# Token shift of a time-mixing layer: by GpSimd arithmetic on two loads, or by an accumulating DMA of pre-scaled rows

### Which function is being tuned?

```python
def rwkv7_mix(p, shift_prev, s0, mu, ...):
    prev = jnp.concatenate([shift_prev[:, None, :], p[:, :-1]], axis=1)
    ps = p + (prev - p) * mu                  # token shift, 1664 columns
    r, k, v, wl, al = jnp.split(ps, ...)      # 512, 512, 512, 64, 64
    w = -softplus(-(w0 + tanh(wl) @ w2)) - 0.5
    a = sigmoid(a0 + al @ a2)
    ...                                       # per-head state recurrence, group norm
    return y, p[:, -1], s_new                 # the last row of p, unmixed, is an output

def even_mix(x, ...):
    p = x @ w_in                              # 1024 -> 4224 columns
    pA, zA, pB, zB = jnp.split(p, ...)
    yA, shift_new, s_new = rwkv7_mix(pA, ...)
    ...
# layer 1, per window: the new cache is the old one moved up by 8 rows, with the new keys and values behind it
new_buf = jnp.stack([kcat, vcat], axis=2)[:, Wb + T - keep:]
```

### What was edited?

The projection, which holds each tile of `p` in PSUM, now writes two versions of the 1664 shift columns: `p mu` and `p - p mu`. VectorE makes both, for even and odd tiles; the stage ring becomes three pairs for these tiles. The first version goes to a new DRAM array `p_b`, the second to `p_pad`. The time mixing loads a tile of `p_pad` and then adds the rows of `p_b`, one row earlier, into it by a DMA with `accum_op=add` that GpSimd issues. One ring of 6 tiles (`rkv`, and 3 for the low-rank columns) replaces `cur`, `prv` and `V`. The unmixed last rows are put together in the outputs by two small accumulating DMAs. The cache copy becomes 21 pieces, one every six tiles from the second chunk on, issued by ScalarE.

```diff
 def project_in(...)
-    NB = 6
+    NB, BESIDE = 6, 6
+    NM = NB // 2
+    slots = lambda n: (n % NM, NM + n % NM) if n < n_mix else (n % NB,)
...
             for n, (c, (lo, rows, dsts)) in enumerate(work):
+                if n >= ends[0] and (n - ends[0]) % BESIDE == 0 and (n - ends[0]) // BESIDE < len(also):
+                    eng.wait_ge(s["tile_done"], n)
+                    also[(n - ends[0]) // BESIDE](eng)
+                if n < n_mix:
+                    if parity == 0:
+                        halves(n, c, rows)
+                    continue
...
-                if also is not None and n == ends[0] + 1 - (ends[0] + 1 + parity) % 2:
-                    also(eng)
...
+            def halves(n, c, rows):
+                cw, (a, b) = width(n), slots(n)
+                dve.wait_ge(s["tile_done"], n + 1)
+                dve.wait_ge(s[f"mu{c % SLOTS}"], 16 * (c // SLOTS + 1))
+                for i, count in zip(slots(n), before[n]):
+                    if count:
+                        dve.wait_ge(s[f"stored{i}"], count)
+                m = min(cw, mix["mu"].shape[1] - c * cw)
+                p, now, then = ps[n % NB][0:rows, 0:m], stage[0:rows, a, 0:m], stage[0:rows, b, 0:m]
+                if m < cw:
+                    nc.vector.tensor_copy(stage[0:rows, a, m:cw], ps[n % NB][0:rows, m:cw])
+                nc.vector.tensor_tensor(then, p, mu_b[0:rows, c % SLOTS, 0:m], ALU.mult).then_inc(s["mix_in"], 1)
+                dve.wait_ge(s["mix_in"], n + 1)
+                nc.vector.tensor_tensor(now, p, then, ALU.subtract).then_inc(s["mix_out"], 1)
...
 def time_mix(...)
-        V_RING, BD_RING, PEND_RING, BONUS_RING = 6, 3, 3, 5
-        cur, prv = sb("cur", [P, SLOTS, NCH, 3, GW]), sb("prv", [P, SLOTS, NCH, 3, GW])
-        V = sb("V", [P, V_RING, AW])
+        IN_RING, LORA_RING, BD_RING, PEND_RING, BONUS_RING = 6, 3, 3, 3, 5
+        rkv = sb("rkv", [P, IN_RING, NCH, 3, GW])
...
             def load(t):
-                if t >= SLOTS:
-                    sp.wait_ge(s["kp"], t - SLOTS + 1)
-                    sp.wait_ge(s["r_nat"], t - SLOTS + 1)
-                    sp.wait_ge(s["shifted"], t - SLOTS + 1)
+                if t >= LORA_RING:
+                    sp.wait_ge(*shifted(t - LORA_RING))
+                    sp.wait_ge(s["lora_T"], t - LORA_RING + 1)
+                if t >= IN_RING:
+                    sp.wait_ge(s["gated"], t - IN_RING + 1)
+                for dst, src in places(t, p_s if t == NPT else p_pad[PAD + t * P:PAD + (t + 1) * P]):
+                    sp.dma_start(dst, src).then_inc(s[f"loaded{t % LORA_RING}"], 16)
...
             def shift(t):
-                b = t % SLOTS
-                pool.wait_ge(s[f"loaded{b}"], 16 * LOADS * (t // SLOTS + 1))
-                x, c = [a[:, b].rearrange("p c a n -> p c (a n)") for a in (prv, cur)]
-                xl, cl = lprv[:, b, :], lcur[:, b, :]
-                g.tensor_tensor(xl, xl, cl, ALU.subtract)
-                do(g.tensor_tensor(x, x, c, ALU.subtract))
-                g.tensor_tensor(xl, xl, mu_l[:], ALU.mult)
-                do(g.tensor_tensor(x, x, each(mu_b[:], NCH), ALU.mult))
-                g.tensor_tensor(xl, xl, cl, ALU.add)
...
-                g.tensor_tensor(by_chunk(V[:, t % V_RING, :]), x[:, :, 2 * GW:], c[:, :, 2 * GW:], ALU.add)
-                g.tensor_tensor(x[:, :, 0:2 * GW], x[:, :, 0:2 * GW], c[:, :, 0:2 * GW], ALU.add).then_inc(s["shifted"], 1)
+                pool.wait_ge(s[f"loaded{t % LORA_RING}"], 16 * LOADS * (t // LORA_RING + 1))
+                if t == NPT:
+                    pool.wait_ge(s["first_out"], 16)
+                for dst, src in places(t, p_sp if t == NPT else p_b[PAD - 1 + t * P:PAD - 1 + (t + 1) * P]):
+                    pool.dma_start(dst, src, accum_op=ALU.add).then_inc(s[f"shifted{t % LORA_RING}"], 16)
...
             for t in range(STEPS):
+                if has(t + 3):
+                    shift(t + 3)
                 if has(t + 1):
                     keys(t + 1)
                 if has(t - 2):
                     finish_a(t - 2)
-                if has(t + 3):
-                    shift(t + 3)
                 if has(t - 2):
                     finish(t - 2)
...
         def shift_caches():
             for w, cache in zip(WINDOWS, caches):
+                n = -(-(w - DT) // P)
+                for lo in range(0, w - DT, -(-(w - DT) // n)):
+                    hi = min(w - DT, lo + -(-(w - DT) // n))
+                    yield lambda eng, ...: eng.dma_start(o[f"kv{w}_sample"][lo:hi]..., cache[DT + lo:DT + hi]...)
```

More of the change, by code:

```diff
@@ L94, in _, with project_in @@
                         sp.sem_clear(sem)
-def project_in(nc, ph, x_high, x_low, chunks, kept, x_source=None, ident=None, pad_rows=(), few=None, beside=None):
-    NB = 6
+def project_in(nc, ph, x_high, x_low, chunks, kept, x_source=None, ident=None, pad_rows=(), few=None, beside=(), mix=None):
+    NB, BESIDE = 6, 6
+    NM = NB // 2
     CW = max(w.shape[1] for w, _ in chunks)
@@ L111, in project_in, with out_sem @@
     thin_at = {c: n for n, (c, tile) in enumerate(work) if tile[0] is None}
+    n_mix = sum(len(t) for _, t in chunks[:len(mix["dsts"])]) if mix else 0
+    slots = lambda n: (n % NM, NM + n % NM) if n < n_mix else (n % NB,)
+    def out_sem(n):
+        return ("mix_out", n + 1) if n < n_mix else ("odd_out" if n % 2 else "even_out", len(range(n, n_mix - 1, -2)))
     width = lambda n: P if work[n][1][0] is None else chunks[work[n][0]][0].shape[1]
@@ L120, in project_in @@
             x_in = ctx.enter_context(nc.sbuf_tensor(f"{ph}_x_in", [P, SLOTS, KD, P], FP32))
+        if mix:
+            mu_b = ctx.enter_context(nc.sbuf_tensor(f"{ph}_mu", [P, SLOTS, CW], FP32))
         ps = [ctx.enter_context(nc.psum_tensor(f"{ph}_ps{i}", [P, 512], FP32)) for i in range(NB)]
         s = Sems(nc, ctx, ph, "one ident_zero ident w_high w0_high w0_low w_split tile_done even_out odd_out "
-                              "x_high x_split x_loaded0 x_loaded1 " + " ".join(f"stored{i}" for i in range(NB)), kept)
+                              "mu0 mu1 mix_in mix_out x_high x_split x_loaded0 x_loaded1 " + " ".join(f"stored{i}" for i in range(NB)), kept)
         block = ctx.enter_context(nc.Block())
@@ L185, in _ @@
                 if n >= NB:
-                    pe.wait_ge(s["odd_out" if n % 2 else "even_out"], (n - NB) // 2 + 1)
+                    done, count = out_sem(n - NB)
+                    pe.wait_ge(s[done], count)
                 if lo is None:
@@ L201, in project_in @@
         for n, (c, (lo, rows, dsts)) in enumerate(work):
-            before.append(stores[n % NB])
-            stores[n % NB] += 16 * len(dsts)
+            before.append([stores[i] for i in slots(n)])
+            for i, d in zip(slots(n), (dsts, mix["dsts"][c][n - (ends[c] - len(chunks[c][1]))] if n < n_mix else ())):
+                stores[i] += 16 * len(d)
         def first_w(j):
@@ L208, in first_w, with copy_out @@
             return wc[:, 0, ks, 0:cw], w_high[:, 0, ks, 0:cw], w_low[:, 0, ks, 0:cw]
-        def copy_out(eng, copy, parity, out_sem, split, split_w, also=None):
+        def copy_out(eng, copy, parity, out_sem, split, split_w, also=(), halves=None):
             if x_source is not None:
@@ L221, in copy_out @@
                 eng.wait_ge(s["tile_done"], n + 1)
-                if before[n]:
-                    eng.wait_ge(s[f"stored{n % NB}"], before[n])
+                for i, count in zip(slots(n), before[n]):
+                    if count:
+                        eng.wait_ge(s[f"stored{i}"], count)
                 copy(stage[0:rows, n % NB, 0:cw], ps[n % NB][0:rows, 0:cw]).then_inc(out_sem, 1)
-                if also is not None and n == ends[0] + 1 - (ends[0] + 1 + parity) % 2:
-                    also(eng)
         @block.vector
@@ L242, in low_w @@
                 dve.sem_inc(s["w_split"], 1)
-            copy_out(dve, nc.vector.tensor_copy, 0, s["even_out"], low_part, low_w)
+            def halves(n, c, rows):
+                cw, (a, b) = width(n), slots(n)
+                dve.wait_ge(s["tile_done"], n + 1)
+                dve.wait_ge(s[f"mu{c % SLOTS}"], 16 * (c // SLOTS + 1))
+                for i, count in zip(slots(n), before[n]):
+                    if count:
+                        dve.wait_ge(s[f"stored{i}"], count)
[6 more added lines that the diff above has]
+                nc.vector.tensor_tensor(now, p, then, ALU.subtract).then_inc(s["mix_out"], 1)
+            copy_out(dve, nc.vector.tensor_copy, 0, s["even_out"], low_part, low_w, halves=halves)
         @block.scalar
@@ L266, in load_x, with load_mu @@
                     .then_inc(s[f"x_loaded{t % SLOTS}"], 16)
+            def load_mu(c):
+                if c >= SLOTS:
+                    sp.wait_ge(s["mix_out"], ends[c - SLOTS])
+                cw = chunks[c][0].shape[1]
+                mu_c = mix["mu"][:, c * cw:min((c + 1) * cw, mix["mu"].shape[1])]
```

(85 more changed lines are left out.)

46 lines of the change are left out of this document (23 added, 23 removed).

### What did one profiled run look like?

One profiled execution on the slowest core, in us unless ns is written; L12 is line 12 of the kernel. 1 busy time (PEld: TensorE's weight loads), 2 busy tenths in 40 slices (PEclk: granted clock), 3 DMA queues, 4 the chain that ended last, 5 costly groups with the idle time before them and its releaser, 6 DMA issues. The chain is left out here.

```text
span 2352.0 us, 49478 instructions; the slowest of 8 cores (2319.8 to 2352.0 us)
## 1 busy us (share of the span) xinstructions
PE 1860.0 (79%) x22061; PEld 1579.0 (67%) x22061; DVE 837.0 (36%) x1463; ACT 412.3 (18%) x873; POOL 889.0 (38%) x487
## 2 busy tenths in 40 slices
PE   4959999999998378787878789078867999964354
PEld 4959999999998267676767678034436777753221
DVE  3200000000000367778887876235541000032224
ACT  2200000000000133333333233012211000032210
POOL 3101111111320555657575653446643556400102
PEclk8979999999999589898989899589988999987677
DMA  6692222111211412121212110464503333237511
GB/s 182 155 174 92 70 69 69 63 63 62 82 64 54 110 31 61 41 65 41 65 40 65 37 41 13 128 239 161 153 21 135 113 109 116 76 123 181 169 68 73
DMA packets 112795, 215.98 MB, mean 92 GB/s; under 512 B 14508, under 2 KB 64356, under 8 KB 112408
## 3 DMA queue, kind: packets, MB, share of 16 engines
q1 hardware_dynamic: 102224, 160.35, 23.7%
q0 software_dynamic: 10112, 41.53, 5.4%
q10 hardware_dynamic: 248, 10.94, 2.5%
HBM read 161.94 MB, written 69.26 MB: 98 GB/s over the span
## 5 line engine op out<-in xcount | busy, mean ns | idle before, releaser
L196 PE MATMUL ei_ps<-ei_w_high,x_high 128*128 128x336 f32 (+4 forms) x1616 | 495.9, 307 | 55.1 <-DVE ei_stage L225 23.8
L196 PE MATMUL ei_ps<-ei_w_high,x_low 128*128 128x336 f32 (+4 forms) x1616 | 495.9, 307 | 0.0
L196 PE MATMUL ei_ps<-ei_w_low,x_high 128*128 128x336 f32 (+4 forms) x1616 | 495.6, 307 | 0.0
L196 PEld LDWEIGHTS ei_ps<-ei_w_high,x_high 128*128 128x128 f32 (+2 forms) x1616 | 298.4, 185 | 58.0 <-issue 35.6
L196 PEld LDWEIGHTS ei_ps<-ei_w_low,x_high 128*128 128x128 f32 (+2 forms) x1616 | 298.7, 185 | 1.8
L196 PEld LDWEIGHTS ei_ps<-ei_w_high,x_low 128*128 128x128 f32 (+2 forms) x1616 | 297.8, 184 | 1.8
L225 DVE COPY ei_stage<-ei_ps 128x336 f32<-128x336 f32 (+4 forms) x101 | 48.4, 479 | 614.2 <-PE ei_ps L196 559.2
L161 POOL TENSOR_TENSOR ei_w_high<-ei_w,ei_one 128x2688 fp32r<-128x2688 f32 (+1 forms) x13 | 54.2, 4167 | 539.1 <-PE ei_ps L196 529.6
L1164 PE MATMUL eo_b<-eo_w,eo_yT 128*128 128x512 f32 (+1 forms) x352 | 165.5, 631 | 8.8 <-ACT eo_yT L1279 8.8
L225 ACT COPY ei_stage<-ei_ps 128x336 f32<-128x336 f32 (+4 forms) x101 | 42.2, 418 | 623.4 <-PE ei_ps L196 571.9
L196 PE MATMUL oi_ps<-oi_w_high,x_high 128*128 128x512 f32 (+1 forms) x352 | 141.9, 403 | 6.1 <-POOL oi_w_low L164 6.1
(11 more groups left out here) (269 smaller groups left out, 3249.9 us busy)
## 6 DMA issues: line engine op xcount, KB each, us to landing
oi_w<-in_odd_w_in POOLq DMA_DIRECT2D x10, 2048.0 KB, 9.0
s_p<-ei_stage SPq DMA_DIRECT2D x120, 168.0 KB
eo_taps<-s_p SPq DMA_DIRECT2D x30, 512.0 KB, 7.3
em_cur<-s_p SPq DMA_DIRECT2D x32, 384.0 KB, 5.3
em_prv<-s_p SPq DMA_DIRECT2D x32, 384.0 KB, 7.1
ei_w<-in_w_rec POOLq DMA_DIRECT2D x8, 1344.0 KB, 8.8
s_p<-oi_stage SPq DMA_DIRECT2D x42, 256.0 KB, 2.0
out_kv_sample<-in_cache ACTq DMA_DIRECT2D x1, 8160.0 KB
```

The costliest lines, as they stand in the source:

```text
L196: mm = nc.tensor.matmul(ps[n % NB][0:rows, 0:cw], x[:, k, lo:lo + rows], y[:, b, k, 0:cw], start=(k == 0 and i == 0), stop=(k == KD - 1 an ...
```

### How fast was the old version?

| | |
|---|---|
| median of 3 runs | 2354.32 us (2351.23 to 2385.1) |
| profiled execution | 2353.84 us, span of its slowest core 2352.0 us |
| spans of the 8 cores | 2319.8 to 2352.0 us, granted clock 0.888 to 0.901 |
| first projection, 0 to about 785 us | TensorE busy 58 to 59 us of each slice of 58 to 59 us, except 118 to 176 us: 34.19 us |
| time mixing, 1000 to 1100 us | TensorE busy 82.09, VectorE 80.01, ScalarE 33.98, GpSimd 61.45 us of 100 |

### What did the forecast say?

TensorE bounds the first projection except for one hole; in time mixing its largest wait is for masked blocks. Gains 23 + 48 + 6 = 77 us, less some 4: 2354 - 73 = 2281 us, range 2250 to 2316.

### Did it help?

Run time went down by 5.3%.

The changed kernel took 2229.54 us, the median of 4 runs (2223.56 to 2257.31), beside 2353.51 us for the kernel before (4 runs): ratio 0.9468, 95% interval 0.9442 to 0.9494. Four of the experiments (the cache copy alone, the arithmetic left out, the products at the masks, the filled wait) ran on a chip where many executions fell in a slower state, so two of them have no ratio, and the stages of core 1, whose die was not disturbed in any profile used here, carry the comparison.

The account below looks back on a forecast made before the run.

Parts of the forecast that it names:

- where the collision is: Time mixing, masked blocks: VectorE's addition takes 3.20 us beside GpSimd's 3.60 us shift subtraction, 0.42 before; TensorE waits 3.48 us.
- the mixing term: Time mixing: taking shift arithmetic off GpSimd saves 2.8 us for each of 17 tiles, some 48 us.
- and a few more: Time mixing: unpriced extra gain where small operations behind the mask addition also ran beside the shift.
- the clock: Some 4 us taken back from the 77 us gain, for TensorE's clock and issuing three DMAs per tile on GpSimd.
- the hole in the projection: First projection: the whole cache copy holds back stores, TensorE stands 23.8 us; copying in pieces gives 23 us back.
- the start of the stage: Time mixing start: TensorE waits 28.3 us for the first shifted tile; load plus second DMA saves perhaps 6 us.
- the accumulating DMAs are hidden: Time mixing: accumulating DMAs are issued three tiles ahead, so their latency is hidden.
- The strongest way to the other side: Accumulating DMAs slow or late, some 3 us wait per tile, doubled stores stall the projection again: about 2358 us.

### Why was the forecast right in its direction and too small by 51 us?

**The main cause.** GpSimd's token-shift arithmetic held up VectorE, above all at the masks of each tile (the masked blocks of the next tile, which VectorE prepares and TensorE multiplies), and the time mixing cannot go on without them. With only the long subtract, multiply and r/k addition taken out of the kernel before, and its double loads, rings and order kept, the time mixing of core 1 fell from 638.5 us to 544.8 us; the whole change made it 544.4. With products of the same shapes put back on GpSimd at the masks of the changed kernel it was 640.4 again. The kernel as a whole was 4.5% faster in the first case (ratio 0.9546); the change with all its parts makes it 5.3% faster (0.9468).

**Right: where the collision is.** The prediction named the 128x256 addition on VectorE that takes 0.42 us alone and 3.20 us beside GpSimd's 3.60 us subtraction, and TensorE's 3.48 us wait behind it. After the change that addition takes 0.42 us each time, and TensorE's wait for the masks fell from 62.6 us to 13.2 us on core 1, 4 us of it ahead of the first block product. The Trainium skill, page "SBUF — State Buffer", section "SBUF: two separate sides", says that a VectorE operation with two inputs in SBUF and a GpSimd operation that reads SBUF lock each other out for a whole instruction. By that rule the trace agrees: the slow addition ended at 1141.17, GpSimd's subtraction at 1140.88.

**Wrong: the size of the mixing term.** The prediction counted 2.8 us per tile for TensorE's wait at the masks, 48 us in all, "and a few more" for the small operations behind; measured are 94 us on core 1, 5.9 per step of 16. The wait that it priced came out about as counted: inside the stage TensorE waited 58.6 us for the masks before and 13.2 after, 45 less. The step that failed is that it priced one collision and one wait, and put the rest at a few microseconds. TensorE's other idle time in the stage fell by 18 us on balance, above all the waits for VectorE's operations in the block inverse (14.8 to 1.0 us) and for an operand from ScalarE (13.2 to 4.8), and the same matmuls took 31 us less, which the paragraph on the clock takes up. One such wait, in the traced step of the kernel before: VectorE was held a second time, for 2.70 us until 1145.09, by an operation on 8 columns beside GpSimd's multiply, its operation for the block inverse came at 1145.93, and TensorE stood for it:

```profile
1146.39 0.68 PE L954 MATMUL em_b<-em_Ym,em_TX 64*64 64x64 f32 x16 [1.01 <-DVE em_Ym L729]
```

The groups of VectorE on core 1 in the time mixing, before (behind the bar: busy us in all, mean ns of one, then idle us ahead of it):

```profile
L720 DVE TENSOR_TENSOR em_AM<-em_AM,em_cst 128x256 f32<-128x256 f32 x32 | 53.5, 1671 | 1.1
L634 DVE TENSOR_SCALAR em_ss<-em_ss 128x8 f32<-128x8 f32 x15 | 34.1, 2271 | 0.5
L724 DVE TENSOR_TENSOR em_TX<-em_AM,em_cst 128x256 f32<-128x256 f32 x32 | 23.0, 719 | 1.1
L668 DVE TENSOR_TENSOR em_y<-em_y,em_mean 128x512 f32<-128x512 f32 x15 | 21.5, 1433 | 0.5
L667 DVE TENSOR_SCALAR em_mean<-em_mean 128x8 f32<-128x8 f32 x15 | 12.1, 804 | 0.5
```

and after, the same operations:

```profile
L781 DVE TENSOR_TENSOR em_AM<-em_AM,em_cst 128x256 f32<-128x256 f32 x32 | 13.6, 425 | 1.1
L785 DVE TENSOR_TENSOR em_TX<-em_AM,em_cst 128x256 f32<-128x256 f32 x32 | 13.6, 425 | 1.1
L729 DVE TENSOR_TENSOR em_y<-em_y,em_mean 128x512 f32<-128x512 f32 x15 | 10.4, 693 | 0.5
L728 DVE TENSOR_SCALAR em_mean<-em_mean 128x8 f32<-128x8 f32 x15 | 2.6, 176 | 0.5
L695 DVE TENSOR_SCALAR em_ss<-em_ss 128x8 f32<-128x8 f32 x15 | 2.6, 172 | 0.5
```

The mask addition gave back 39.9 us (53.5 - 13.6); it is the operation that was priced. The four others gave 61.5 us: 31.5 for the scalar operation on 8 columns, 9.4, 11.1 and 9.5. In the trace of the slowest core the first of them met the second pass of the shift (the multiply, 3.62 us). The other scalar operation met the shift's last addition: it took 0.94 us and ended at 1108.83, the addition at 1108.79. The operation on 128x512 behind it met one of GpSimd's output operations, which the change keeps but which now falls elsewhere in the step. In all, VectorE's busy time in the stage fell by 92.8 us (493.8 to 401.0), less than the five together, as one group, a scalar operation on 128x512, grew from 7.2 to 18.7 us. The sum is nearly what the stage lost (94 us), but that is one trace pair and no law: with seven products on a spare tile put on GpSimd at the start of each step VectorE had 61 us more and the stage 27.

**Wrong: the clock.** The prediction took 4 us back for TensorE's clock and for the issue of the DMAs. In the kernel before, the granted clock fell behind the long wait. Two windows of one step, with busy time of TensorE's matmuls, its weight loads, VectorE, ScalarE and GpSimd (each with its number of instructions), then granted clock, DMA share and GB/s:

```profile
1137.50:1141.80 4.30, 0.68 (x16) 0.54 (x16) 4.23 (x5) 0.37 (x1) 4.22 (x3) 0.99 0.00 0
1141.80:1146.00 4.20, 3.57 (x80) 3.44 (x80) 4.17 (x5) 0.74 (x2) 4.12 (x3) 0.60 0.01 4
```

The first is at 0.99, nearly all at the upper level of 2.4 GHz, the second at 0.60, most of it at the lower level of 1.2. With the wait gone the mean of the stage went from 0.92 to 0.99, and the 13932 matmuls took 501.0 us instead of 531.8; with the products put back at the masks it was 0.91 again, and they took 529.0. TensorE's idle time fell by 63 us (106.9 to 43.7), its busy time by 31. So the clock rose where the sum had it cost a little. How much of the 31 us the stage owes to the clock is open: with matmuls on constants put into the wait of the kernel before, the mean clock was 0.97 and the kernel's own matmuls took 21 us less, yet the kernel gained nothing (ratio 1.002), but that fill was too long (4.15 us for a wait of 3.5) and the clock fell behind the next wait.

**Right: the hole in the projection, but its price net of the rest was missed.** I counted 23 us back for the cache copy in pieces. Alone, on one chip, the pieces brought the projection of core 1 to 700.9 us, where a kernel with the whole copy took 727.5, so 27. What I missed is that the other part of the change gives some back: with both, the projection took 711.3 us, and 715.1 with products added later in the kernel, on the chip of the 700.9. The whole change thus brought 18 us here. I had held that two VectorE operations per tile and doubled stores cost nothing. Core 1 shows where: from 60 to 118 us TensorE was busy for 52.66 us of 58 after the change, and for all 58.00 with the pieces alone. Columns as in the windows above, after the change first, then the pieces alone:

```profile
60.00:118.00 58.00, 52.66 (x326) 50.96 (x327) 25.21 (x40) 8.66 (x9) 11.55 (x3) 0.97 0.58 156
118.00:176.00 58.00, 58.00 (x379) 57.30 (x378) 15.97 (x32) 0.00 (x0) 8.00 (x2) 1.00 0.45 139
```

```profile
60.00:118.00 58.00, 58.00 (x368) 57.30 (x367) 12.78 (x17) 11.00 (x16) 11.56 (x3) 0.97 0.52 140
```

From the second chunk on nothing is lost. In the first chunk VectorE also splits the x tiles and DMA carries x; which of the two costs the 10 us was not tried. That chunk was not bound by TensorE alone in the kernel before either: on its slowest core TensorE waited 10.7 us for VectorE's split of x and was busy for 28.73 of the first 60 us.

**Too small: the start of the stage.** I took 6 us for a DMA in place of the first tile's arithmetic; the gap between the last matmul of the projection and the first block product fell by 17.1 us on core 1 (72.9 to 55.8), and by 13 us on average over the eight cores (69.7 to 56.5). With the long passes of the arithmetic left out of the kernel before and nothing else it fell to 60.2 us on core 1 and to 58.8 on average, so most of it is the same GpSimd work, of which two tiles stand ahead of the first masks.

**Right: the accumulating DMAs are hidden.** Issued three tiles ahead, they landed in a median of 6.3 us, the plain loads in 5.2 (384 KB each, slowest core), and TensorE waited for one once, 2.2 us, at the start. The strongest way to the other side, late accumulating DMAs at each tile, did not come.

### What carries over to other kernels?

When TensorE's waits end with VectorE, list every group of VectorE whose mean lies far above what the same size takes elsewhere, the tiny ones above all; one of them in a timeline is not the price. Then ask which stand on the chain: with products put on GpSimd at the masks, 78 us more of VectorE cost the stage 96; with the same products at the start of the step, 61 us more cost 27. GpSimd work that nobody waits for was free in neither place, but much cheaper away from the masks, so moving such work within the step is worth trying before it is turned into a DMA; the shift itself was not moved here.

### What was new about the hardware?

- An operation on 8 columns can be held nearly as long as one on 256 (3.20 us). `TENSOR_SCALAR` 128x8 took 0.17 us alone and 2.70 us beside a GpSimd multiply, ending with it. `TENSOR_REDUCE` 128x512 took 0.67 us beside the same multiply and 0.67 without; the Trainium skill, "SBUF — State Buffer", section "Who interferes with whom", says that reduces never contend on this chip, and that agrees.
- The engine that is made to wait also ran slower afterwards: a wait of 3.48 us on TensorE was followed by 4.2 us at a granted clock of 0.60, and the 16 block products right behind it took 1.12 us, where 16 a few microseconds earlier took 0.68.
- GpSimd spends 1.2 us on the issue of an accumulating DMA of 384 KB and 1.7 us on one of 64 KB, as the profile counts them (slowest core of after, in the time mixing):

```profile
L595 POOL DMA_DIRECT2D em_rkv<-s_p_before x24 | 24.3, 1195 | 29.1 <-DMA em_low<-s_p 29.1
L595 POOL DMA_DIRECT2D em_low<-s_p_before x13 | 22.5, 1728 | 0.0
```
